# 16x16 diagonal blocks of a triangular inverse moved from TensorE to VectorE through DRAM, with the step order written out

### What is the reference?

```python
def gated_deltanet(q, k, v, z, a, bgate, conv_w, a_log, dt_bias, norm_g):
    ...
    decay = jnp.exp(jnp.where(causal, gam[..., :, None] - gam[..., None, :], -jnp.inf))
    kk = jnp.einsum('bhnid,bhnjd->bhnij', k, k)
    lower = jnp.where(strict, beta[..., :, None] * kk * decay, 0.0)
    tmat = lower + jnp.eye(c, dtype=f32)                     # c = 64
    rhs = jnp.concatenate([beta[..., None] * v, (beta * jnp.exp(gam))[..., None] * k], axis=-1)
    sol = lax.linalg.triangular_solve(tmat, rhs, left_side=True, lower=True, unit_diagonal=True)
    u, w = sol[..., :dv], sol[..., dv:]
    ...
    def step(s, inp):
        u_c, w_c, a_c, qd_c, kd_c, gl_c = inp
        v_new = u_c - jnp.einsum('bhck,bhkv->bhcv', w_c, s)
        o = jnp.einsum('bhck,bhkv->bhcv', qd_c, s) + jnp.einsum('bhij,bhjv->bhiv', a_c, v_new)
        s = gl_c[..., None, None] * s + jnp.einsum('bhck,bhcv->bhkv', kd_c, v_new)
        return s, o
...
x = x + jnp.concatenate([o_a, o_b, o_c, o_d], axis=-1) @ w_out
h = rmsnorm(x, norm2_g)
gate, val = jnp.split(causal_dwconv(h @ ffn_w_up, ffn_conv_w), 2, axis=-1)
return x + (jax.nn.silu(gate) * val) @ ffn_w_down            # D_FF = 2816
```

### What does the change do?

Levels 0 to 3 of the doubling (BASE = 4) are dropped for both pairs. In their place the 16x16 diagonal blocks of the lower parts (64 blocks a pair) are written to a DRAM scratch with 8 transfers a pair, read back so that each block is one partition of a 128x256 tile (`d16`), inverted by column elimination on VectorE (step `solve`: 15 rounds of a product and a subtraction, the subtractions on up to 64 elements a partition), written to DRAM whole, and read into the diagonal of the cleared `X` with 8 transfers a pair. The transfers stand in the weights' queue ahead of unit 5, with their waits. Levels 4 and 5 run on TensorE as before. The order of steps is a written list, PLAN, instead of the woven one; in it more attention and output steps follow the last delta-net step. Some unused semaphores go. The rest of the kernel is the same.

```diff
+BASE = 4
+SUBS = 1 << BASE
...
-EARLY = (["mvA"], ["bt"], ["lt0", "lt1"])
-FILL = ["mvB", "lt2", "lt3", "uA", "uB", "z 0", "mk0", "z 1", "mk1", "su", "cq", "horner 0", "bu 0",
-        "css", "zm", "bu 1", "kvss", "cqn 0", "scan 0", "mlaq", "mlak0", "mlak1", "y 0", "gelu 0",
-        "mlavA", "mlavB", "glu 0", "glu 1", "score 0", "score 1", "diag 0", "score 2", "diag 1"]
-LEAD = 0
-PACE = (0.0, 0.114, 0.339, 0.424, 0.552, 0.625, 0.714, 0.803, 1.0)
-
-
-CONSTS = [("ident", P), ("zeros", HALO), ("istack", CH), ("blockones", P), ("dmask", CH), ("level", LEVELS * CH),
+PLAN = """
+rms.0 misc:0-8 s5coef.0 rmssum.0 misc! norm.0 k0 v0 s5tab.0 q silu.k0 silu.v0 silu.q k1 v1:0-8 rows.0
+gnorm.0 qss:0-1 ckv:0-4 v1! rows.1 ckv:4-8 tok gates.0 qss! ckv! silu.k1 silu.v1 mvA:0-3 gkk.0 mvA:3-8 mvA!
+bt gkq.0 lt0 lt1 mvB:0-4 gnorm.1 mvB:4-8 mvB! lt2 gates.1 lt3 uA:0-3 gkk.1 uA:3-4 gv.0 uA:4-8 gkq.1 solve.0
+uA! uB mk0:0-2 gv.1 mk0:2-3 z.0 mk0:3-8 mk0! mk1:0-1 z.1 mk1:1-5 m1.0.4 mk1:5-7 m2.0.4 m1.1.4 mk1:7-8 m1.0.5
+m2.1.4 mk1! horner.0 su cq:0-1 m1.1.5 cq:1-2 m2.0.5 cq! css:0-1 bu.0 yt.0 m2.1.5 css! bu.1 scan.0 guw.0
+zm:0-2 yt.1 zm:2-4 zm! kvss:0-1 cqn.0 gpt.0 kvss! guw.1 mlaq:0-1 y.0 mlaq! gelu.0 rec.0.0 mlak0:0-1 gpt.1
+mlak0! mlak1:0-1 glu.0 rec.0.1 rec.1.0 glu.1 score.0 rec.0.2 mlak1! rec.1.1 mlavA score.1 score.2 mlavB:0-1
+rec.1.2 diag.0 rec.0.3 rec.1.3 mlavB! diag.1 rec.0.4 pt.0 rec.1.4 rec.0.5 score.3 diag.2 pt.1 rec.0.6
+rec.1.5 diag.3 score.4 out.0 pv.0 gws.0 diag.4 pt.2 score.5 rec.1.6 pv.1 gfin.0 gws.1 diag.5 gout.0 pt.3
+pv.2 gfin.1 gout.1 gfac.0 gfac.1 pt.4 gouT.0 gouT.1 out.1 score.6 out.2 diag.6 pv.3 pt.5 pv.4 score.7 diag.7
+pt.6 out.3 pv.5 out.4 out.6 pt.7 pv.6 pv.7 out.5 out.7
+"""
...
+        d16, x16, t16 = (att[:, SUBS * SUBS * n:SUBS * SUBS * (n + 1)].rearrange("p (i n) -> p i n", i=SUBS) for n in range(3))
...
+        subs_dram = nc.dram_tensor("subs_dram", (2, PAIRS, 2 * SUBS_DMAS, NCH, SUBS, SUBS), F32, kind="Internal").ap()
...
-        def chain(p):
-            levels = [(s, (p, l)) for l in range(1, LEVELS) for s in ("m1", "m2")]
-            return ([("gkk", p), ("gkq", p), ("gv", p), ("m1", (p, 0))] + levels + [("yt", p), ("guw", p), ("gpt", p)]
-                    + [("rec", (p, c)) for c in range(NCH - 1)] + [("gws", p), ("gfin", p), ("gout", p), ("gfac", p), ("gouT", p)])
...
-        ORDER += woven(c0[4:4 + LEAD] + side_by_side(c0[4 + LEAD:], c1), fill)
-        ORDER += [("out", MIX_ORDER.index(k)) for k in (0, 5, 1)]
+        def step_of(word):
+
+            if "." in word:
+                step, *args = word.split(".")
+                args = [int(x) if x.isdigit() else x for x in args]
+                return [(step, args[0] if len(args) == 1 else tuple(args))]
+            if word[-1] == "!":
+                return [("evac", word[:-1])]
+            if ":" in word:
+                name, parts = word.split(":")
+                first, end = parts.split("-")
+                return [("proj", (name, i)) for i in range(int(first), int(end))]
+            return tile(word)
+
+        ORDER = [step for word in PLAN.split() for step in step_of(word)]
...
+                if u == SUBS_AT:
+
+                    for p in range(PAIRS):
+                        sp.wait_ge(pre_dve[p], LT_DONE)
+                        for b in range(2 * SUBS_DMAS):
+                            a_, q = divmod(b, SUBS_DMAS)
+                            sp.dma_start(subs_dram[0, p, b].rearrange("c j i -> j c i"),
+                                         blocks_of[p]["LT"][SUBS * b:SUBS * b + SUBS, :, a_, SUBS * q:SUBS * q + SUBS]
+                                         ).then_inc(sub_out[p], 16)
+                        sp.wait_ge(sub_out[p], 16 * 2 * SUBS_DMAS)
+                        sp.dma_start(d16[CH * p:CH * p + CH].rearrange("b i n -> b (i n)"),
+                                     subs_dram[0, p].rearrange("b c j i -> (b c) (j i)")).then_inc(sub_there[p], 16)
+                    sp.wait_ge(sub_solved, 1)
+                    sp.dma_start(subs_dram[1].rearrange("p b c j i -> (p b c) (j i)"),
+                                 x16.rearrange("p i n -> p (i n)")).then_inc(sub_back, 16)
+                    sp.wait_ge(sub_back, 16)
+                    for p in range(PAIRS):
+                        sp.wait_ge(x_clear[p], 1)
+                        for b in range(2 * SUBS_DMAS):
+                            q = b % SUBS_DMAS
+                            sp.dma_start(stack_of[p]["X"][SUBS * b:SUBS * b + SUBS, :, SUBS * q:SUBS * q + SUBS],
+                                         subs_dram[1, p, b].rearrange("c i n -> i c n")).then_inc(sub_in[p], 16)
...
-                pe.wait_ge(x_ready[p], l + 1)
+                if l < BASE:
+                    pe.wait_ge(sub_in[p], 16 * 2 * SUBS_DMAS)
+                else:
+                    pe.wait_ge(x_ready[p], l - BASE + 1)
...
-                    if l == 0:
+                    if l == BASE:
                         pe.wait_ge(pre_dve[p], BETA_V)
-                    else:
-                        inverse_transposed(p, l - 1, (step, arg))
+                    inverse_transposed(p, l - 1, (step, arg))
                     for c in range(NCH):
-                        ins = strips(col(p, c), blocks(blocks_of[p]["LT"], c), istack if l == 0 else stack_of[p]["X"][:, c])
+                        ins = strips(col(p, c), blocks(blocks_of[p]["LT"], c), stack_of[p]["X"][:, c])
...
+                elif step == "solve":
+
+                    dve.wait_ge(sub_ones, 2)
+                    for p in range(PAIRS):
+                        dve.wait_ge(sub_there[p], 16)
+                    for j in range(SUBS - 1):
+                        low, n = SUBS - 1 - j, j + 1
+                        link(dve.tensor_tensor(t16[:, 0:low, 0:n], d16[:, j, n:].unsqueeze(2).broadcast_to([P, low, n]),
+                                               x16[:, j, 0:n].unsqueeze(1).broadcast_to([P, low, n]), ALU.mult))
+                        ins = dve.tensor_tensor(x16[:, n:, 0:n], x16[:, n:, 0:n], t16[:, 0:low, 0:n], ALU.subtract)
+                        if j < SUBS - 2:
+                            link(ins)
+                    ins.then_inc(sub_solved, 1)
...
+                elif step == "gkq":
+                    p = arg
+                    pool.wait_ge(pre_dve[p], ATT_DONE)
+                    pool.memset(flat(stack_of[p]["X"]), 0.0).then_inc(x_clear[p], 1)
+                    if p == 0:
+                        x16_flat = x16.rearrange("p i n -> p (i n)")
+                        pool.memset(x16_flat, 0.0).then_inc(sub_ones, 1)
+                        pool.wait_ge(sub_ones, 1)
+                        pool.memset(x16_flat[:, 0:SUBS * SUBS:SUBS + 1], 1.0).then_inc(sub_ones, 1)
```

More of the change, by code:

```diff
@@ L62 @@
 MIX_ORDER = [6, 7, 2, 3, 4, 5, 0, 1]
-EARLY = (["mvA"], ["bt"], ["lt0", "lt1"])
-FILL = ["mvB", "lt2", "lt3", "uA", "uB", "z 0", "mk0", "z 1", "mk1", "su", "cq", "horner 0", "bu 0",
-        "css", "zm", "bu 1", "kvss", "cqn 0", "scan 0", "mlaq", "mlak0", "mlak1", "y 0", "gelu 0",
-        "mlavA", "mlavB", "glu 0", "glu 1", "score 0", "score 1", "diag 0", "score 2", "diag 1"]
-LEAD = 0
-PACE = (0.0, 0.114, 0.339, 0.424, 0.552, 0.625, 0.714, 0.803, 1.0)
-CONSTS = [("ident", P), ("zeros", HALO), ("istack", CH), ("blockones", P), ("dmask", CH), ("level", LEVELS * CH),
+PLAN = """
[11 more added lines that the diff above has]
+"""
+CONSTS = [("ident", P), ("zeros", HALO), ("istack", CH), ("blockones", P), ("dmask", CH), ("level", (LEVELS - BASE) * CH),
           ("selbc", 2 * P), ("seltok", 16), ("scanmask", L), ("steps", P), ("ropec", L), ("ropes", L), ("bmask", 2),
@@ L91 @@
 VEC_COLS = _at
+SUBS_DMAS = CH // SUBS
+SUBS_AT = 5
 UNIT = 4 * D
@@ L117, in constants @@
     put("dmask", np.where(i >= j, 0.0, -BIG).astype(np.float32))
-    for l in range(LEVELS):
+    for l in range(BASE, LEVELS):
         s = 1 << l
         m = (j > i) & (i // (2 * s) == j // (2 * s)) & (i // s != j // s)
-        c[:, CO["level"] + CH * l:CO["level"] + CH * (l + 1)] = m
+        c[:, CO["level"] + CH * (l - BASE):CO["level"] + CH * (l - BASE + 1)] = m
     for p in range(PAIRS):
@@ L408, in hybrid_core @@
         z_ready = sem("z_silu_ready")
+        sub_out, sub_in, x_clear = sems("sub_blocks_apart"), sems("sub_inverses_in_place"), sems("inverse_cleared")
+        sub_there = sems("sub_blocks_by_rows")
+        sub_ones, sub_solved, sub_back = sem("sub_inverses_set"), sem("sub_inverses_done"), sem("sub_inverses_out")
         (s5_act, s5_dve, mag_ready, rot_ready, power_ready, bbd_ready, ct_ready, z_ps, z_used, zred_ready,
@@ L421, in hybrid_core @@
             "attention_mixed"))
-        out_done, x2_ready, x2_sq, h2_t, h2_act, h2_dve = (sem(n) for n in (
-            "out_product", "x2_ready", "x2_squares", "h2_transposed", "h2_by_scalar", "h2_by_vector"))
-        up_done, up_scaled, up_tap, up_mid, up_conv, up_silu, g_ready, row_diag, row_ps, row_ready, down_done = (
```

(31 more changed lines are left out.)

### What does the profiler show before the change?

One profiled execution on the slowest core, in us unless ns is written; L12 is line 12 of the kernel. 1 busy time (PEld: TensorE's weight loads), 2 busy tenths in 40 slices (PEclk: granted clock), 3 DMA queues, 4 the chain that ended last, 5 costly groups with the idle time before them and its releaser, 6 DMA issues.

```text
span 336.5 us, 8970 instructions; the slowest of 8 cores (327.1 to 336.5 us)
## 1 busy us (share of the span) xinstructions
PE 295.8 (88%) x3988; PEld 212.0 (63%) x3988; DVE 146.2 (43%) x356; ACT 109.8 (33%) x242; POOL 60.1 (18%) x122
## 2 busy tenths in 40 slices
PE   5799889678999999999999879989795788897993
PEld 2344534276688887665988655757694386866771
DVE  2976568653562215272123874543123222223250
ACT  3420854263603211212345565334131111111132
POOL 9500299921110000000251450000000000000000
PEclk9599999769999999999999989999899597887786
DMA  6999342510000006000252928941999999999401
GB/s 206 296 308 314 118 128 123 177 75 0 2 2 2 0 2 224 27 2 2 65 222 80 311 113 273 304 177 34 329 310 326 325 310 382 321 351 318 169 2 31
DMA packets 7301, 56.85 MB, mean 169 GB/s; under 512 B 1888, under 2 KB 1888, under 8 KB 3808
## 3 DMA queue, kind: packets, MB, share of 16 engines
q1 hardware_dynamic: 7264, 56.30, 50.5%
HBM read 56.03 MB, written 0.26 MB: 167 GB/s over the span
## 4 chain that ended last, share of the span: by engine, by line
PE 72%; DVE 13%; issue 6%; ACT 5%; POOL 1%; DMA 1%; SPq 0%; DVEq 0%; ACTq 0%; POOLq 0%
PE ps L643 69%; PE ps L748 3%; DMA hT<-frame 1%; DVE hT L1362 1%; DVE q L1441 1%; ACT L1049 1%; DVE arena L1566 1%; DVE zred L1570 1%; DVE arena L1586 1%; ACT arena L1081 1%; DVE gkv L1324 1%; PE ps L714 1%; DVE arena L1589 1%; DVE rows L1452 1%; DVE gq L1324 0%
## 5 line engine op out<-in xcount | busy, mean ns | idle before, releaser
L643 PE MATMUL ps<-hT,ring 128*64 128x66 f32 (+2 forms) x432 | 71.0, 341 | 6.0 <-DVE hT L1362 3.9
L643 PEld LDWEIGHTS ps<-hT,ring 128*64 128x64 f32 (+1 forms) x432 | 34.1, 155 | 35.9 <-issue 34.1
L643 PEld LDWEIGHTS ps<-arena 128*64 128x64 f32 (+1 forms) x828 | 33.2, 143 | 13.9 <-issue 8.7
L643 PE MATMUL ps<-arena 128*64 128x64 f32 (+1 forms) x828 | 38.5, 231 | 2.9 <-DVE gkv L1531 2.9
L643 PE MATMUL ps<-mok,arena 128*64 128x66 f32 x768 | 27.5, 238 | 8.5 <-issue 8.5
L643 PEld LDWEIGHTS ps<-mok,arena 128*64 128x64 f32 x768 | 26.9, 153 | 9.9 <-issue 9.9
L643 PE MATMUL ps<-ring,hT 128*128 128x256 f32 x128 | 30.7, 391 | 0.0
L1056 ACT ACTIVATE arena<-ps 64x512 f32<-64x512 f32 x24 | 14.2, 590 | 45.3 <-PE ps L748 45.0
L1294 ACT ACTIVATE magz<-const,vec 128x64 f32<-128x64 f32 x44 | 11.7, 336 | 48.2 <-DVE const L1637 48.1
L643 PEld LDWEIGHTS ps<-ring,hT 128*128 128x128 f32 x128 | 24.0, 194 | 3.5
L1637 DVE TENSOR_TENSOR const<-ps,gate 128x264 f32<-128x264 f32 x11 | 4.8, 433 | 49.0 <-PE ps L643 39.6
(11 more groups left out here) (298 smaller groups left out, 445.0 us busy)
## 6 DMA issues: line engine op xcount, KB each, us to landing
ring<-weights SPq DMA_DIRECT2D x11, 2048.0 KB, 19.0
arena<-weights SPq DMA_DIRECT2D x8, 2048.0 KB, 23.4
hT<-weights SPq DMA_DIRECT2D x2, 2048.0 KB, 23.0
hT<-frame SPq DMA_DIRECT2D x8, 256.0 KB, 6.1
ring<-weights SPq DMA_DIRECT2D x4, 512.0 KB, 10.9
rot<-weights SPq DMA_DIRECT2D x2, 1024.0 KB, 17.2
s5w<-weights SPq DMA_DIRECT2D x2, 1024.0 KB, 20.4
const<-constants SPq DMA_DIRECT2D x1, 1610.0 KB, 15.1
```

The source lines that it names most:

```text
L643: return pe.matmul(out, lhsT, rhs, start=start, stop=stop)
```

### How fast was the old version?

| | |
|---|---|
| time, median of 3 runs | 339.24 us (337.93 to 340.77) |
| profiled execution, its own time | 338.23 us |
| its span on the slowest core (core 5) | 336.5 us |
| spans of the 8 cores | 327.1 to 336.5 us |
| PE busy | 295.8 us (88%) |
| PEld busy | 212.0 us (63%) |
| DVE busy | 146.2 us (43%) |
| ACT busy | 109.8 us (33%) |
| POOL busy | 60.1 us (18%) |
| DMA | 56.85 MB, 7301 packets |

### What did the forecast say?

TensorE was taken to bound the kernel where the change acts, the FFN's weights from 240 us. Sum: 339.2 - 21 + 3 + 2 - 9 = 314, less about 2 us for gaps: 312 us, 8 in 10 between 299 and 326.

### Faster or slower?

Faster: a run takes 10.3% less time than it did.

The changed kernel takes 304.69 us (median; 302.19 to 306.61), before 339.28 us: ratio 0.8975, 95% interval 0.8898 to 0.9052. It is 34.6 us faster. The profiled execution took 305.19 us, its span on the slowest core (core 0) is 303.4 us, the spans of the 8 cores are 297.9 to 303.4 us.

The account below looks back on a forecast made before the run.

Parts of the forecast that it names:

- end 18 us earlier: End of mixing, ahead of the FFN: said to come about 18 us earlier, while transfers into the delta net's slots start about 30 us earlier.
- The removed work: Inverse on TensorE: four m1, three m2 and three transposes fewer per pair, 10.5 us a pair, 21 us for both, all on the path.
- The trip: Second pair's lower part through DRAM to first pair's X in place: estimated 25 us, with about 30 us of projection work between.
- The 3 us of stalls: TensorE ahead of level 4: 0 to 4 us of stalls expected, entered in the sum as 3 us of loss.
- the 2 us for thin filler: Remaining inverse levels on TensorE: some 2 us lost from shorter gaps between them, whose filler is thin.
- The terms for gaps and clock: Ahead of the end of mixing: about 2 us saved for gaps that PLAN fills; the sum had no clock term.
- the 5 us of loss: Ahead of and between the remaining levels: 3 us of stalls and 2 us for thin filler, both added to the time.
- 2 us for gaps around the first gates: Around the first gates: PLAN fills gaps there, about 2 us saved, taking the sum from 314 to 312 us.
- The FFN step: FFN, from 240 us: weights bound it; transfers starting earlier into the delta net's slots save 9 us of waiting.
- The other side: DRAM trip of 60 us instead of 25: TensorE stands over 30 us ahead of level 4, about 345 us; slower by over 1%: 0.05.

### Why was the prediction right, and where its steps missed?

The prediction was 312 us (299 to 326); the kernel takes 304.7 us, 0.8975 of the time before. The direction and the range held. The sum had mixing (all that stands ahead of the FFN) end 18 us earlier and the FFN 9 us shorter; on the slowest cores mixing ended 32.6 us earlier and the FFN was 0.5 us shorter. These two errors, 14.6 and 8.5 us, go opposite ways, so that the total came within 7 us is partly luck.

**The main cause.** 496 TensorE instructions of the inverse, 21 us, are gone from a stretch in which TensorE is the limit, and the written order keeps TensorE fed there: from 60 us to the end of mixing the kernel went from 177.2 to 144.6 us, 32.6 of the 33.1 us by which the span is shorter. TensorE's busy time there fell by 25.8 us (21 us of steps, about 4 us of clock) and its idle by 6.9 us. Neither half does it alone. The written order with the old inverse took 329.7 us (ratio 0.9757). The new inverse in the old woven order (steps interleaved by fixed shares) gave a ratio of 1.0505, and even with its trip through DRAM and its solve left out 336.8 us (0.9972): TensorE's idle in that stretch then rose to 27.6 us and its clock fell to 0.89. So taking the steps out is worth 25 us in the written order (329.7 to 304.7 us) and next to nothing in the woven one with its old shares.

**The removed work held.** Seven product steps of 1.08 us and three transposes of 0.98 us a pair were forecast, 21 us for both pairs; the whole kernel has the 496 instructions fewer, and of the other 4.8 us by which the busy time fell about 4 are explained by the clock.

**The trip was well estimated and cost less.** 25 us were put down from the second pair's lower part to the first pair's blocks back in place, an estimate with no row behind it. In the run with the new inverse in the woven order, where TensorE waits for it, it took 22.9 us. The inversion of the blocks on VectorE (the solve) took 7.3 us for its 30 operations, forecast 6 to 8. The 3 us of stalls ahead of the first level left to TensorE and the 2 us for thin filler behind it did not come: TensorE is busy for 20.00 of 20 us in each window from 80 to 140 us. With trip and solve left out of the changed kernel the ratio was 0.9004 (0.8918 to 0.909), no less than with them.

**The terms for gaps and clock were mis-sized.** The 14.6 us by which mixing ended earlier than forecast are made up of the 5 us of loss that did not come, of idle that fell by 6.9 us where 2 us for gaps around the first gates were counted, and of the 4.8 us by which busy time fell beyond the 21 us, mostly clock, for which there was no term. What the sum lacked is that the worth of the removed steps hangs on the order. In the woven order with the levels gone, TensorE was busy for only 13.4 us between 80 and 100 us, where the first pair's levels had filled the gaps between the second pair's first steps (18.0 us before), and for 11.1 us between 180 and 200 us, where a small VectorE update of the recurrence stood behind the state-space scan and its products and TensorE waited 4.5 us for it (1.6 us before). The prediction took removed work and order as two terms of a sum. They are not.

**The FFN step failed.** It was said that the weights bound the kernel from 240 us on, that buffers (slots) of the delta net freed earlier would let them come earlier, and that 9 us of waits would go. The slots came free 43 us earlier, and the FFN took 98.8 us against 99.3 us, with 20.8 us of idle against 20.6. A DMA share of 0.99 was read as TensorE waiting for the weights. In neither trace does TensorE wait for a weights transfer in the FFN: 13.7 us of its idle before and 13.9 us after are seven stops put down to "issue", in which it waits for nothing that the profile shows. With the slots freed 8.7 us later than in the change the kernel took 0.8917 (0.8834 to 0.9001) of the time before, no slower than the change (0.8975). The last weights are requested at 257.1 us and used 38 us later. What holds TensorE there are its own products at a clock of 0.83 and those stops, up to 3.0 us each. With half the FFN's bytes the stops came to 5.8 us, on a core that has 11.3 us of them with all bytes. Earlier transfers bring the same bytes, and the stops stayed.

**The other side.** The strongest way to a slower kernel was a trip so long that TensorE stands for 30 us ahead of the first level that is left to it. The trip was not long, but the danger is real where nothing covers it: with the new inverse in the woven order TensorE stood for 13.4 us at that place, was idle for 36.7 us from 60 us to the end of mixing, and the kernel took 356.6 us.

### What carries over to other kernels?

Work taken off the busiest engine is worth its time only where the steps around it keep that engine fed: look in the order of steps for what now comes next to each other, for gaps that the removed steps had filled, and for small updates that queue behind long operations on another engine. A trip through DRAM can be free if independent work of its whole length (here 22.9 us, with 27.5 us of work over it) stands ahead of its first reader. A saturated DMA share is not a wait: before weights are called the limit, find the row in which the engine waits for them, or move the transfers and see.

### What did the runs show of the hardware?

TensorE stops in the middle of steps without a semaphore, about every 128 products (256 instructions with the weight loads), when the DMA engines are full: 0.5 to 3.0 us in the changed kernel's FFN, 4.8 us once in the run with the order alone. The changed kernel's page counts 27 packets of kind instruction with 0.44 MB, 16 KB each. The kernel before has 31, and its 992 instructions more on TensorE, products and weight loads, are 3.9 times 256. With half the FFN's bytes the stops came to 5.8 us in place of 11.3 us on the same core, so the next block of instructions coming late is the likely cause; no run changed the instructions alone, so it is not shown. The Trainium skill, "Runtime: NRT & Kernel Launch", section "Instruction fetch mechanics", says that instructions come in 16 KiB blocks of 256 over a queue of the sequencer's own and that crossing a block is mostly hidden. The trace agrees with the block size and with hiding while the DMA engines are idle (TensorE busy for 13.00 of 13 us from 282 to 295 us, with 545 instructions at a DMA share of 0.01); under full load the measured stops decide.

The granted clock of the FFN, 0.82 before and 0.83 after, was 0.92 in the run of the order alone and 0.97 with half the bytes, on the cores shown. In the changed kernel a long part of it lies at 0.81, between the two levels of 1.2 and 2.4 GHz, with TensorE busy throughout and the DMA engines idle, as this window of core 0 shows (from 285 to 295 us all eight cores stand at 0.81):

```profile
282.00:288.00 6.00, 6.00 (x171) 5.77 (x168) 0.43 (x1) 0.59 (x3) 0.00 (x0) 0.81 0.01 3
```

No run here changed what sets that level. The Trainium skill, "TensorE: Matmul & The Clock Gate", Part 1, names a peak-current limiter that takes a whole die to 13/16 of full clock. The measured 0.81 agrees with 13/16. That it takes a whole die does not hold here: with trip and solve left out of the changed kernel, cores 2 to 5 stood at 0.81 from 285 to 290 us and cores 0, 1, 6 and 7 at 1.00, two of either kind on each die; in the kernel before, from 290 to 295 us, only cores 0 and 1 stood at 1.00 and the other six at 0.81. In the run with half the FFN's bytes all eight cores had 0.95 to 1.00 from 250 to 270 us, with TensorE busy for 20.00 of 20 us on each. What decides it stays open.
